# Sample attention's past scores, new scores and values in four 32-column groups of TensorE, on 8 cores

## The diff under test

The 128 rows of the sample's softmax were ordered (mixer, tile, half, token); they are now (tile, mixer, half, token), so that each tile's 16 rows of A and 16 of B form 32 adjacent rows. Past scores: where the four tiles accumulated into 64 rows, with each tile's queries spread over a zero-filled block of 64 columns, each tile now has a block of 32 columns and its own 32-row group of the output, with no accumulation. The block has zeros for the other mixer's rows, so each mixer's result covers all 128 rows; VectorE adds A's to the mask, then B's on top with the maximum taken there. Past values: a page was one matmul of 64 probabilities' columns against 512 value columns, of which each row used 128; now it is four matmuls of 32 by 128 columns. New scores and new values follow the same layout; the result `sam_sums` is 2 x 128 columns instead of 512, and is turned by two matmuls (64 and 32 columns wide) instead of four of 24.

```diff
--- before.py
+++ after.py
@@ -96,13 +96,13 @@
     r = np.arange(P)[:, None]
     keys = np.concatenate([np.arange(PAST), PAST + np.arange(T)])[None]
     off = PAST + r % T - keys
-    sample = np.where(r < HEAD, log8(times(off)), causal(off)).astype(np.float32)
+    sample = np.where(r // (2 * T) % 2 == 0, log8(times(off)), causal(off)).astype(np.float32)
 
     c = np.zeros((P, CONST_W), np.float32)
     c[:, 0:P] = np.eye(P)
     c[:, 128] = 0.0 if core == 0 else 1.0
     c[:, 129] = np.arange(P) // HALO % 2
-    c[:, 130] = (np.arange(P) >= HEAD) * (np.arange(P) // T % 2)
+    c[:, 130] = (np.arange(P) // (2 * T) % 2) * (np.arange(P) // T % 2)
     c[:, 131] = np.arange(P)
 
 
@@ -163,12 +163,12 @@
 
 
         qhalo = placed("qhalo", XM, [P, KD, 2 * HALO])
-        qsam = placed("qsam", XM + 1024, [P, KD, HEAD])
+        qsam = placed("qsam", XM + 1024, [P, KD, 4 * T])
         vsam = placed("vsam", XM + 3072, [P, KD, T])
         pages = placed("pages", XM + 3328, [P, NPAGE], I32)
         page_rows = placed("page_rows", XM + 3360, [P, NPAGE], I32)
-        sam_sums = placed("sam_sums", XM + 3392, [P, 4 * P])
-        pick = placed("pick", XM + 5440, [P, 4, 3 * T])
+        sam_sums = placed("sam_sums", XM + 3392, [P, 2, P])
+        pick = placed("pick", XM + 5440, [P, 4 * 3 * T])
         rcol = placed("rcol", XM + 5824, [P, KD + 1])
         sample_sq = placed("sample_sq", XM + 5888, [P, KD, T])
         quarters = placed("quarters", XM + 6144, [P, 1])
@@ -714,8 +714,7 @@
                         copy(st_[:, 4 * i:4 * i + 4], aux(f"probs{i}").rearrange("p (k n) -> p k n", n=P))
                     copy(st_[0:T, NPAGE], aux("probs2")[0:T, 0:P])
                 elif job.startswith("past_values"):
-                    rows = slice(0, HEAD) if job[-1] == "A" else slice(HEAD, P)
-                    copy(sam_sums[rows], aux(job)[rows])
+                    copy(sam_sums[:, "AB".index(job[-1])], aux(job)[:, 0:P])
 
             def x_square(k):
                 if k >= 4:
@@ -965,10 +964,11 @@
                 dve.wait_ge(pages_loaded, 16)
                 dve.wait_ge(small_loaded, 32)
                 ts(page_rows[:], pages[:], float(PAGE), marks[:, 3:4], ALU.mult, ALU.add).then_inc(index_ready, 1)
-                unit = ident[:].rearrange("p (m j s t) -> p m j s t", m=2, j=4, s=2)
+                unit = ident[:].rearrange("p (j m s t) -> p j m s t", m=2, j=4, s=2)
                 dve.tensor_reduce(quarters[:], ident[:].rearrange("p (j n) -> p j n", n=32)[:, :, 0], mybir.AxisListType.X, ALU.add).then_inc(index_ready, 1)
-                dve.tensor_copy(pick[:, :, 0:2 * T], ident[:, 0:HEAD].rearrange("p (j n) -> p j n", j=4)).then_inc(pick_ready, 1)
-                tt(pick[:, :, 2 * T:3 * T], unit[:, 1, :, 0], unit[:, 1, :, 1], ALU.add).then_inc(pick_ready, 1)
+                dve.tensor_copy(pick[:, 0:HEAD].rearrange("p (j n) -> p j n", j=4),
+                                ident[:].rearrange("p (j m n) -> p j m n", j=4, m=2)[:, :, 0]).then_inc(pick_ready, 1)
+                tt(pick[:, HEAD:].rearrange("p (j n) -> p j n", j=4), unit[:, :, 1, 0], unit[:, :, 1, 1], ALU.add).then_inc(pick_ready, 1)
 
 
             def w_low(u):
@@ -1041,7 +1041,7 @@
                     dve.tensor_copy(qhalo[rows, :, HALO * s:HALO * (s + 1)], qT[rows, :, 0:HALO]).then_inc(q_blocks, 1)
 
                     for j in range(KD):
-                        o = 2 * T * (j % 4) + T * s
+                        o = 2 * T * (j // 4) + T * s
                         i = dve.tensor_copy(qsam[rows, j, o:o + T], qT[rows, j, HALO + P:OWN])
                     i.then_inc(q_blocks, 1)
 
@@ -1070,16 +1070,19 @@
             def score_rows(job):
 
                 dve.wait_ge(*aux_full(job))
-                rows = slice(0, P) if job == "new_scores" else slice(0, HEAD) if job[-2] == "A" else slice(HEAD, P)
                 i = 2 if job == "new_scores" else int(job[-1])
                 lo, hi = ((0, 512), (512, PAST), (PAST, PAST + T))[i]
-                dve.tensor_tensor_reduce(sp_[rows, lo:hi], ps[rows, aux_bank(job), 0:hi - lo], sp_[rows, lo:hi], 1.0, -3.0e38, ALU.add, ALU.max,
-                                         sstat[rows, i:i + 1]).then_inc(aux_out_dve, 1)
+                if job[-2] == "A":
+                    tt(sp_[:, lo:hi], ps[:, aux_bank(job), 0:hi - lo], sp_[:, lo:hi], ALU.add).then_inc(aux_out_dve, 1)
+                    return
+                if job[-2] == "B":
+                    dve.wait_ge(*aux_read(f"past_scoresA{i}"))
+                dve.tensor_tensor_reduce(sp_[:, lo:hi], ps[:, aux_bank(job), 0:hi - lo], sp_[:, lo:hi], 1.0, -3.0e38, ALU.add, ALU.max,
+                                         sstat[:, i:i + 1]).then_inc(aux_out_dve, 1)
 
             def sample_softmax():
                 dve.wait_ge(*aux_read("new_scores"))
-                for rows in (slice(0, HEAD), slice(HEAD, P)):
-                    tt(sstat[rows, 3:4], sstat[rows, 0:1], sstat[rows, 1:2], ALU.max).then_inc(sam_max, 1)
+                tt(sstat[:, 3:4], sstat[:, 0:1], sstat[:, 1:2], ALU.max).then_inc(sam_max, 2)
                 dve.wait_ge(sam_max, 2)
                 tt(sstat[:, 6:7], sstat[:, 3:4], sstat[:, 2:3], ALU.max).then_inc(sam_max, 2)
                 dve.wait_ge(sam_max, 4)
@@ -1095,15 +1098,17 @@
 
                 dve.wait_ge(*aux_full("new_values"))
                 dve.wait_ge(*aux_read("past_valuesB"))
-                tt(sam_sums[:], ps[:, aux_bank("new_values")], sam_sums[:], ALU.add).then_inc(aux_out_dve, 1)
+                tt(sam_sums[:], ps[:, aux_bank("new_values"), 0:2 * P].rearrange("p (m n) -> p m n", m=2), sam_sums[:],
+                   ALU.add).then_inc(aux_out_dve, 1)
 
             def sample_place():
                 dve.wait_ge(*aux_full("sample_turned"))
-                b = ps[:, aux_bank("sample_turned"), 0:4 * 3 * T].rearrange("p (j n) -> p j n", j=4)
+                b = ps[:, aux_bank("sample_turned")]
+                a = b[:, 0:HEAD].rearrange("p (j n) -> p j n", j=4)
                 for s in range(2):
                     rows = slice(HEAD * s, HEAD * (s + 1))
-                    dve.tensor_copy(oT[rows, 0:4, HALO + P:OWN], b[rows, :, T * s:T * (s + 1)]).then_inc(sam_rows, 1)
-                dve.tensor_copy(oT[:, 4:8, HALO + P:OWN], b[:, :, 2 * T:3 * T]).then_inc(aux_out_dve, 1)
+                    dve.tensor_copy(oT[rows, 0:4, HALO + P:OWN], a[rows, :, T * s:T * (s + 1)]).then_inc(sam_rows, 1)
+                dve.tensor_copy(oT[:, 4:8, HALO + P:OWN], b[:, HEAD:4 * 3 * T].rearrange("p (j n) -> p j n", j=4)).then_inc(aux_out_dve, 1)
 
             dve.wait_ge(gains_loaded, 16)
             for k in range(KD):
@@ -1545,16 +1550,17 @@
                     pe.wait_ge(q_blocks, 4)
                     pe.wait_ge(cache_loaded, 16 * (9 if mix else 1))
                     for i in range(2):
-                        b = aux(f"{job}{i}")[HEAD * mix:HEAD * (mix + 1)].rearrange("p (k n) -> p k n", k=4)
+                        b = aux(f"{job}{i}").rearrange("p (k n) -> p k n", k=4)
                         for j in range(4):
-                            r = mm(b, qsam[:, 4 * mix + j], cache[:, 4 * i:4 * i + 4, j], start=(j == 0), stop=(j == 3))
+                            r = mm(b[32 * j:32 * (j + 1)], qsam[:, 4 * mix + j], cache[:, 4 * i:4 * i + 4, j], start=True, stop=True)
                         r.then_inc(aux_done, 1)
                 elif job == "new_scores":
                     pe.wait_ge(k_ready, KD)
                     b = aux(job)
-                    for j in range(KD):
-                        rows = slice(HEAD * (j // 4), HEAD * (j // 4 + 1))
-                        r = mm(b[rows, 0:T], qsam[:, j], kT[:, j, S:NT], start=(j % 4 == 0), stop=(j % 4 == 3))
+                    for mix in range(2):
+                        for j in range(4):
+                            t = 4 * mix + j
+                            r = mm(b[32 * j:32 * (j + 1), 0:T], qsam[:, t], kT[:, t, S:NT], start=(mix == 0), stop=(mix == 1))
                     r.then_inc(aux_done, 1)
                 elif job.startswith("vt"):
                     turn_values(int(job[2]))
@@ -1569,12 +1575,13 @@
                 else:
 
                     mix = "AB".index(job[-1])
-                    rows = slice(HEAD * mix, HEAD * (mix + 1))
                     pe.wait_ge(*aux_read("probs2"))
                     pe.wait_ge(cache_loaded, 16 * (18 if mix else 10))
-                    b = aux(job)[rows].rearrange("p (j n) -> p j n", j=4)
+                    b = aux(job)
                     for k in range(NPAGE):
-                        r = mm(b, st_[:, k, rows], cache[:, k], start=(k == 0), stop=(k == NPAGE - 1))
+                        for j in range(4):
+                            rows = slice(32 * j, 32 * (j + 1))
+                            r = mm(b[rows, 0:P], st_[:, k, rows], cache[:, k, j], start=(k == 0), stop=(k == NPAGE - 1))
                     r.then_inc(aux_done, 1)
 
             first_units()
@@ -1671,8 +1678,9 @@
```

(9 more changed lines are left out.)

## What the kernel has to compute

```python
def dilated_branch_sample(q, k_all, v_all, window, dil, n_prev):      # mixer A, three (window, dilation) pairs
    ...
    s = jnp.einsum('bthd,btmhd->bthm', q, kg)
    ...
    o = jnp.einsum('bthm,btmhd->bthd', e, vg) / den

def diff_attn_sample(q, k_past, v_past, k_new, v_new, lam):           # mixer B
    ...
    a = (probs(qf[..., :HEAD_DIM], kp[..., :HEAD_DIM], kn[..., :HEAD_DIM])
         - lam * probs(qf[..., HEAD_DIM:], kp[..., HEAD_DIM:], kn[..., HEAD_DIM:]))
    return (jnp.einsum('bhtk,bkhd->bthd', a[..., :P], v_past.astype(jnp.float32))
            + jnp.einsum('bhtk,bkhd->bthd', a[..., P:], v_new.astype(jnp.float32)))
```

## Baseline

| | |
|---|---|
| time, median of 3 runs | 649.54 us (647.76 to 651.74) |
| the profiled execution's own time | 652.8 us |
| its span, slowest core (of 643.7 to 650.0) | 650.0 us |
| TensorE busy | 617.1 us (95%), 4329 matmul instructions |
| VectorE busy | 415.1 us (64%) |
| ScalarE busy | 314.0 us (48%) |
| GpSimd busy | 190.0 us (29%) |
| chain that ended last | TensorE 86%, VectorE 5%, ScalarE 3%, issue 2%, DMA 2% |
| projection units, line 1502, in the chain | 25% |
| past scores, line 1550, and past values, line 1577, in the chain | 2% each |

### One profiled run, no edit

The page is one execution under the profiler, slowest core; times in us unless marked ns, Lnnn a source line. Parts: engine busy times, 40 slices in busy tenths (PEclk is TensorE's granted clock), DMA queues, the critical chain, the costliest instruction groups (busy, mean ns, idle before and its releaser), DMA issues.

```text
span 650.0 us, 11012 instructions; the slowest of 8 cores (643.7 to 650.0 us)
## 1 busy us (share of the span) xinstructions
PE 617.1 (95%) x4329; PEld 566.7 (87%) x4329; DVE 415.1 (64%) x640; ACT 314.0 (48%) x548; POOL 190.0 (29%) x192
## 2 busy tenths in 40 slices
PE   4999999999999999879968999999999999999996
PEld 4789696999979969547658999999999899999996
DVE  3826894664311210387677788889876489999773
ACT  4744100010301110356735777777764587878760
POOL 0100050000005000220000288888121178888100
PEclk9899898999999999979987999999999699999999
DMA  8844951611105111330156888889965288989901
GB/s 228 297 139 153 319 162 53 244 47 39 62 33 158 37 33 39 125 130 0 32 163 185 248 265 259 265 280 322 310 198 191 45 262 275 275 279 328 327 3 34
DMA packets 30338, 111.26 MB, mean 171 GB/s; under 512 B 4648, under 2 KB 6952, under 8 KB 29520
## 3 DMA queue, kind: packets, MB, share of 16 engines
q1 hardware_dynamic: 26288, 96.26, 46.3%
q0 software_dynamic: 2240, 13.82, 6.8%
q10 hardware_dynamic: 1760, 0.49, 0.3%
HBM read 104.57 MB, written 5.99 MB: 170 GB/s over the span
## 4 chain that ended last, share of the span: by engine, by line
PE 86%; DVE 5%; ACT 3%; issue 2%; DMA 2%; SPq 1%; POOL 1%; DVEq 0%; ACTq 0%
PE ps L1437 32%; PE ps L1502 25%; PE ps L1436 12%; PE ps L1469 3%; PE ps L1550 2%; PE ps L1577 2%; DVE sm L1177 2%; DMA xraw<-x_all 2%; PE ps L1439 1%; PE ps L1710 1%; PE ps L1752 1%; ACT sm L769 1%; PE ps L1640 1%; PE ps L1776 1%; PE ps L1519 1%
## 5 line engine op out<-in xcount | busy, mean ns | idle before, releaser
L1252 DVE TENSOR_TENSOR clo<-craw,chi 128x1024 fp32r<-128x1024 f32 (+1 forms) x130 | 176.1, 1362 | 9.9 <-ACT chi L833 9.9
L1437 PE MATMUL ps<-xm_b,chi 128*128 128x304 f32 (+1 forms) x704 | 172.8, 337 | 0.0
L833 ACT ACTIVATE chi<-craw 128x1024 fp32r<-128x1024 f32 (+1 forms) x130 | 146.6, 1130 | 26.6 <-PE ps L1437 26.5
L1436 PE MATMUL ps<-xm_b,clo 128*128 128x152 f32 (+1 forms) x616 | 146.3, 237 | 0.0
L1502 PE MATMUL ps<-xs,whi 128*128 128x344 f32 x672 | 129.3, 327 | 0.0
L1437 PEld LDWEIGHTS ps<-xm_b,chi 128*128 128x128 f32 x704 | 127.2, 190 | 0.1
L1436 PEld LDWEIGHTS ps<-xm_b,clo 128*128 128x128 f32 x616 | 118.5, 192 | 0.0
L1502 PEld LDWEIGHTS ps<-xs,whi 128*128 128x128 f32 x672 | 111.9, 194 | 3.5 <-issue 3.4
L1437 PE MATMUL ps<-hm,chi 128*128 128x304 f32 (+1 forms) x352 | 86.2, 338 | 0.0
L616 POOL TENSOR_TENSOR gate<-gate,frstd 128x152 f32<-128x152 f32 (+1 forms) x44 | 65.2, 1481 | 57.5 <-DVE gate L1327 57.1
L1436 PE MATMUL ps<-hm,clo 128*128 128x152 f32 (+1 forms) x336 | 77.9, 232 | 0.0
(11 more groups left out here) (239 smaller groups left out, 877.1 us busy)
## 6 DMA issues: line engine op xcount, KB each, us to landing
craw<-w_gu SPq DMA_DIRECT2D x88, 512.0 KB, 5.4
craw<-w_down SPq DMA_DIRECT2D x32, 704.0 KB, 7.9
wraw<-w_in SPq DMA_DIRECT2D x22, 512.0 KB, 5.9
xraw<-x_all SPq DMA_DIRECT2D x8, 516.0 KB, 11.5
craw<-w_out SPq DMA_DIRECT2D x8, 512.0 KB, 6.6
cache<-win_k POOLq DMA_DIRECT2D x1, 2048.0 KB
o_win_k<-cache POOLq DMA_DIRECT2D x1, 2048.0 KB, 10.7
cache<-win_v POOLq DMA_DIRECT2D x1, 2048.0 KB
```

Of the source, the lines that this page charges most:

```text
L833: act.activation(chi[c % HI][:, 0:n], craw[c % RAW][:, 0:n], ACT.Copy).then_inc(chunk_hi, 1)
L1252: tt(clo[c % RAW][:, 0:n], craw[c % RAW][:, 0:n], chi[c % HI][:, 0:n].bitcast(F32), ALU.subtract).then_inc(chunk_lo, 1)
L1436: mm(bank[:, n:2 * n], w[1][:, tile], xk[:, 0], start=False, stop=False)
L1437: r = mm(bank[:, 0:2 * n].rearrange("p (s n) -> p s n", s=2), w[0][:, tile], xk, start=start, stop=stop)
```

## Expected

The prediction took TensorE to bound the kernel in the input projection; 12.2 (past scores) - 1.0 (wait) + 7.7 (past values) - 0.4 (clock) = 18.5 us less, giving 631 us, 8 in 10 between 626 and 640.

## On the chip

Faster: a run takes 2.8% less time than it did.

| | before | after |
|---|---|---|
| time, median of 4 runs | 650.47 us (647.76 to 651.74) | 630.94 us (629.73 to 635.32) |
| ratio | | 0.9717 (95%: 0.9658 to 0.9777) |
| span of the profiled execution, slowest core | 650.0 us | 627.9 us |
| spans of the eight cores | 643.7 to 650.0 us | 621.6 to 627.9 us |
| TensorE busy | 617.1 us | 592.0 us |

A forecast was written before the change was run, and what follows sets the result against it.

The forecast's parts named there:

- TensorE's queue bounds the projection: Input projection: units and sample jobs follow without a gap, so nearly every microsecond taken from a job comes off the end.
- Past scores, 12.2 us less: Two jobs of past scores in the projection: 15.9 us become 3.7 us, priced by the halo scores' four groups.
- About 1 us comes back: Unit behind mixer A's scores: could begin near 75.3 us, but waits for VectorE's key scaling until 76.4 us.
- Past values, 7.7 us less: Two jobs of past values, 7.05 us each: 64 records at an estimated 0.05 us make 3.2 us a job.
- 0.4 us taken off for a lower granted clock: Denser stage of the projection: a slightly lower granted clock was to cost 0.4 us of the gain.
- New scores, new values and the turns, a few tenths: New scores, new values and turned sums: change by a few tenths, partly where VectorE and ScalarE set the pace.
- The sum of 18.5 us: Whole kernel: the gain from all terms, 12.2 - 1.0 + 7.7 - 0.4 us, giving 631 us.
- The way to the other side: Neighbouring groups' short matmuls do not overlap: values 35 us instead of 14.1, time 658 us; slower by over 1%: 0.04.

## Looking back

### Why the prediction was right

The main cause of the measured gain is that four 32-column groups of TensorE work at once. When both kernels were measured again side by side, the changed one took 632.68 us and the one before 655.84 us, 23.2 us more. With the overlap of groups taken out of the changed kernel as far as the order and the rows of its matmuls allow, it took 652.56 us on the same chip: 19.9 of the 23.2 us (good to about 1 us, as the kernel before was 1.0 us faster in that series). (Past scores went into one group for all tiles, which leaves out rows 32 to 127 of the scores, and past values group after group; the matmuls were as many and of the same size.) Most of the rest is overlap as well: in that kernel a job of past values still took 5.93 instead of 7.05 us, since the end of one group and the start of the next ran side by side, about 1.2 us a job. New scores were 0.6 us shorter.

1. **TensorE's queue bounds the projection, so a job's time comes off the end.** Right. From the first past score to the new scores, which holds both jobs of scores, TensorE's queue took 12.3 us less; from there to the halo scores, which holds both jobs of values, 10.8 us less. The time fell by 19.5 us in the first measurement and 23.2 us in the repeated one, and the part behind the projection did not grow (369.1 us before, 367.2 after).

2. **Past scores, 12.2 us less, priced by the halo scores, which already use four groups for records of the same length.** Right. Each job takes 1.85 us at a full clock (2.24 us at a granted clock of 0.81, as the first job ran when the changed kernel was profiled again); before, it took 7.01 to 8.56 us by core. The middle of the eight cores is 15.2 us for both jobs before and 3.7 us after, 11.5 us less; the 12.2 us were those of the slowest core. Narrower weights have no part in it: with 32 columns of weights but all tiles in one group a job took 6.98 us at a full clock, against 7.01 us with 64 columns.

3. **About 1 us comes back, since the unit behind the first scores also waits for VectorE to scale the first keys.** Right. In the first profile the pause is there on all eight cores: 0.2 to 2.2 us on seven (1.4 in the middle, 1.76 on the slowest core), and some 3 us on the eighth, where the chain goes back to a transfer of weights. Where it was longer than foreseen, VectorE's scaling was late itself: it stands behind the low part of a later unit's weights, and those had landed late. When the changed kernel was profiled again, the pause was 0.6 us in the middle, and absent on two cores. With the scaling moved ahead of that instruction it vanished on every core, and the time was 1.3 us lower, which is within the noise of the runs.

4. **Past values, 7.7 us less.** The mechanism was right, the size too small: 2 x (7.05 - 1.96) = 10.2 us. The term that was mis-sized is the cost of a record of 32 x 128 in four groups, set at 0.05 us for the weight load that each needs; it is 1.96 / 64 = 0.031 us. The loads cost nothing on top: in a job of 1.96 us they are busy for 1.72 us and the matmuls for 1.96 us, which could not be if one waited for the other. With all eight pages of one group before the next group's, the same records took 5.93 us a job, one every 0.109 us inside a group. The Trainium skill, page "TensorEngine Tiling (Array Packing)", section "Key Properties", says that different tiles can load weights and multiply in parallel; the trace agrees, as 64 loads of 0.11 us and 64 matmul records of 0.27 us fit into 1.96 us. The Trainium skill, page "TensorE: Matmul & The Clock Gate", section "The mechanism" of Part 3, says that a weight load overlaps with running matmuls only when the row group differs. Here all loads use all 128 rows, and they overlap with matmuls both when the column groups alternate (1.72 of 1.96 us) and when one comes after another (5.7 of 5.93 us), so here the measurement decides.

5. **0.4 us taken off for a lower granted clock.** Wrong in sign. The six units between the first scores and the new scores took 70.9 us before (middle of eight cores), 68.7 us in the changed kernel's first profile and 69.7 us in its second: 1.2 to 2.2 us less. With the past scores long again (all tiles in one group) on the chip of that second profile, the six units took 70.45 us in the middle, against 69.7, and the last four of them took 46.1 to 47.2 us, against 45.7 on four cores and 46.2 to 46.3 on the other four. So the units behind the short scores ran at a higher clock, and not at a lower one.

6. **New scores, new values and the turns, a few tenths.** Right, at the upper end: the new scores went from 0.82 to 0.24 us; the stretch with new values and the turns changed by 0.1 us of 15.0.

The path became 23.2 us shorter in the first pair of profiles: 11.5 us in the past scores less 1.4 for the pause, 10.2 in the past values, 2.2 in the six units, 0.6 in the new scores and 0.1 in the turns. The sum of 18.5 us was 4.7 us too small. That 631 us was foreseen and 630.94 measured is luck: in the first measurement the medians differ by only 19.5 us (by the interval of the ratio, 14.5 to 22.2 us), in the repeated one by 23.2 us. The way to the other side, records of neighbouring groups that pay their full latency, did not come: even with one group after another a record cost 0.109 us, and not its 0.27 us of latency.

### What to carry to other kernels

Small matmuls that use few columns of weights cost TensorE their full streaming time, wide or narrow; they get cheap when consecutive ones stand in different column groups, so write the loop over groups inside the loop that accumulates. Price such a change by a group of the same kernel that already has the form, and by busy time over count, not by the mean of one record; where groups follow each other, look at the starts of the records too, since neighbouring groups overlap at their border. When a job ahead of a unit shrinks, look for what the unit waits for besides its turn: an instruction of another engine that was hidden behind the job comes out, and moving it ahead of one that waits for a transfer may be free.

### What the runs showed of the hardware

- Four column groups reach nearly four times the rate: 512 columns in each of 16 records take 6.98 us in one group and 1.85 us in four, a factor of 3.8. For 128 columns a record, 5.93 us and 1.96 us, a factor of 3.0.
- Inside one group a record of 128 columns costs 0.109 us with 32 columns of weights (past values, one group after another) as with 128 (turned values, 8 in 0.87 us), and 512 columns in one group cost 6.98 us in 16 records with 32 columns of weights, 7.01 us with 64.
- Where eight pages of one group are followed by eight of the next, about four records at the border run side by side with the neighbour's, 0.4 us at each of three borders. That is why 64 records of 128 columns take 5.93 us and not the 7.1 us of one row of records.
- The granted clock falls to 0.81 of its 2.4 GHz level for 5 to 15 us at a time in the projection and comes back to 1.00 while TensorE stays busy. With long past scores (the kernel before, and the two runs with the scores in one group) the 288 records of units behind the second job took 46.1 to 47.3 us on all 24 cores; with short ones they took 45.7 us on 36 of 40 cores, and 46.2 to 46.3 us on the 4 others, all of one die. The fall around the first scores is there in most runs of either kind and absent on all cores of one, so it isn't theirs. That the long scores bring on the later falls is the likely reading, as both came back when the scores alone were made long; that 4 cores fell without them shows that they aren't needed. The Trainium skill, page "TensorE: Matmul & The Clock Gate", section "Seeing it yourself", names a peak-current limiter that takes a die to 13/16 of its clock, which is 0.81. The value agrees; that it holds while the load lasts does not show here, as the clock rose again with TensorE at 100%.
